# Forget-gate attention in the last two mixers: the weighing moved one unit later in the order of the engines

## The edit

On TensorE, the order behind an item that carries unit u was: turn u-1, scores u, weigh u-1. It becomes: weigh u-2, scores u, turn u-1. The last weighing gets a place of its own behind item 54. On VectorE, the order was: shift u, (masks and centring), normalise u, take u-1. It becomes: normalise u-1, take u-2, shift u, (masks and centring). ScalarE keeps its order: copy u-1, then exponential u. Buffers and semaphores stay as they are.

```diff
+        LAST_WEIGHED = 54
+
...
                 u = UNIT_BEHIND.get(at)
                 if u is not None:
-                    if u:
-                        turn(u - 1)
+                    if u >= 2:
+                        weigh(u - 2)
                     if u < UNITS2:
                         scores(u)
                     if u:
-                        weigh(u - 1)
+                        turn(u - 1)
+                if at == LAST_WEIGHED:
+                    weigh(UNITS2 - 1)
                 if then:
                     event(*then)
...
                 if 24 <= at < 29:
                     chunk_scaled(at - 24)
+                if u:
+                    normalise(u - 1)
+                    if u >= 2:
+                        take(u - 2)
+                if at == LAST_WEIGHED:
+                    take(UNITS2 - 1)
                 if u is not None and u < UNITS2:
                     shift(u)
...
                 if then and then[0] == "mean":
                     centre(then[1])
-                if u is not None and u < UNITS2:
-                    normalise(u)
-                if u:
-                    take(u - 1)
                 for e in (first, then):
                     if e and e[0] == "square":
                         finish_group(e[1])
```

## What the kernel has to compute

```python
def fox_attention(q, k, v, logf):      # q, k, v: (B, L, H, Dh); H = 8, Dh = 64, L = 528
    c = jnp.cumsum(logf, axis=1).transpose(0, 2, 1)
    def attend(q_blk, c_q, q_pos, k_, v_, c_k, k_pos):
        s = jnp.einsum('bhqd,bhkd->bhqk', q_blk, k_) * scale
        s = s + c_q[..., :, None] - c_k[..., None, :]
        s = jnp.where(k_pos[None, :] <= q_pos[:, None], s, -jnp.inf)
        p = jax.nn.softmax(s, axis=-1)
        return jnp.einsum('bhqk,bhkd->bhqd', p, v_)
...
proj = jnp.einsum('bld,dc->blc', xn, w_in)     # queries, keys, values and gates of all heads
```

## Baseline

| | before |
|---|---|
| median of 3 runs | 3531.85 us |
| lowest and highest | 3528.3 and 3537.35 us |
| the profiled execution | 3539.27 us, its span 3537.2 us |
| TensorE matmul busy | 3431.5 us (97%) |
| VectorE busy | 1629.6 us (46%) |
| ScalarE busy | 1194.4 us (34%) |
| GpSimd busy | 1164.0 us (33%) |
| granted TensorE clock, mean | 0.99 |

### One profiled run, no edit

How to read it: one execution, slowest core, us unless ns; L and a number is a source line. 1 busy time by engine, 2 the same in 40 slices (tenths; PEclk the granted TensorE clock), 3 DMA queues, 4 the chain that set the end, 5 groups by cost and what they waited for, 6 DMA issues and landing times.

```text
span 3537.2 us, 60646 instructions
## 1 busy us (share of the span) xinstructions
PE 3431.5 (97%) x24330; PEld 2996.5 (85%) x24330; DVE 1629.6 (46%) x2808; ACT 1194.4 (34%) x1860; POOL 1164.0 (33%) x805
## 2 busy tenths in 40 slices
PE   8999989999999999999999999999999999999998
PEld 6778788888888888788888889879999998778887
DVE  5967645555211222776741245556312455563121
ACT  4544433333111111454432223364212233542122
POOL 1221122213222233222344453224544532245453
PEclk9999999999999999999999999999999999999999
DMA  5310000002422411111222222112222221122222
GB/s 233 114 66 31 32 2 2 14 29 86 167 91 100 172 66 59 54 48 44 72 92 99 95 98 76 48 49 73 89 95 89 94 74 49 49 78 96 94 100 90
DMA packets 65449, 274.70 MB, mean 78 GB/s; under 512 B 9840, under 2 KB 10992, under 8 KB 62064
## 3 DMA queue, kind: packets, MB, share of 16 engines
q1 hardware_dynamic: 61280, 268.53, 21.4%
q10 hardware_dynamic: 3984, 3.53, 0.3%
HBM read 269.93 MB, written 2.10 MB: 77 GB/s over the span
## 4 chain that ended last, share of the span: by engine, by line
issue 51%; PE 22%; POOL 18%; DVE 6%; ACT 1%; POOLq 0%; PEld 0%; PEldq 0%; DVEq 0%; ACTq 0%
POOL w_lo L387 18%; PE ps L404 10%; PE ps L1557 3%; DVE arena L1845 1%; DVE arena L1831 1%; PE ps L503 1%; PE ps L2086 1%; PE ps L2094 1%; PE ps L2102 1%; PE ps L1640 1%; DVE arena L1901 0%; PE ps L1618 0%; POOLq L382 0%; PE ps L1628 0%; DVE arena L1850 0%
## 5 line engine op out<-in xcount | busy, mean ns | idle before, releaser
L387 POOL TENSOR_TENSOR w_lo<-raw,w_hi 128x512 fp32r<-128x512 f32 (+1 forms) x760 | 1102.7, 1472 | 2139.8 <-ACT w_hi L327 2139.8
L327 ACT CAST w_hi<-raw 128x1024 fp32r<-128x1024 f32 (+1 forms) x380 | 419.9, 1105 | 1583.4 <-PE ps L404 1262.3
L404 PE MATMUL ps<-act_hi,w_hi 128*128 128x512 f32 (+2 forms) x2048 | 578.8, 337 | 9.3 <-POOL w_lo L387 3.7
L404 PE MATMUL ps<-act_lo,w_hi 128*128 128x512 f32 (+2 forms) x2048 | 576.5, 336 | 0.0
L404 PE MATMUL ps<-act_hi,w_lo 128*128 128x512 f32 (+2 forms) x2048 | 576.1, 336 | 0.0
L404 PEld LDWEIGHTS ps<-act_hi,w_hi 128*128 128x128 f32 x2048 | 359.9, 188 | 63.4 <-issue 23.5
L404 PEld LDWEIGHTS ps<-act_hi,w_lo 128*128 128x128 f32 x2048 | 362.2, 188 | 41.8
L404 PEld LDWEIGHTS ps<-act_lo,w_hi 128*128 128x128 f32 x2048 | 362.1, 188 | 40.8
L404 PE MATMUL ps<-ff_hi,w_hi 128*128 128x512 f32 (+2 forms) x1056 | 297.1, 335 | 0.0
L404 PE MATMUL ps<-ff_hi,w_lo 128*128 128x512 f32 (+2 forms) x1056 | 297.1, 335 | 0.0
L404 PE MATMUL ps<-ff_lo,w_hi 128*128 128x512 f32 (+2 forms) x1056 | 296.9, 335 | 0.0
(11 more groups left out here) (493 smaller groups left out, 6084.6 us busy)
## 6 DMA issues: line engine op xcount, KB each, us to landing
raw<-in_gu SPq DMA_DIRECT2D x176, 512.0 KB, 3.5
arena<-in_ada SPq DMA_DIRECT2D x24, 2048.0 KB, 8.5
raw<-in_dn SPq DMA_DIRECT2D x64, 704.0 KB, 4.0
raw<-in_in SPq DMA_DIRECT2D x56, 512.0 KB, 3.5
raw<-in_even_in SPq DMA_DIRECT2D x28, 512.0 KB, 3.5
raw<-in_odd_in SPq DMA_DIRECT2D x24, 512.0 KB, 3.5
raw<-in_out SPq DMA_DIRECT2D x16, 512.0 KB, 3.5
raw<-in_even_out SPq DMA_DIRECT2D x8, 512.0 KB, 3.5
```

The source lines that it names most:

```text
L327: act.copy(w_hi[:, j, 0:cols], raw[:, j, 0:cols]).then_inc(s["hi_ready"], 1)
L387: ins = pool.tensor_tensor(w_lo[:, j, c], raw[:, j, c], w_hi[:, j, c].bitcast(F32), ALU.subtract)
L404: mm = pe.matmul(ps[:, 2 * j + b, 0:cn], wt[:, j, w], acts[:, k, c0:c0 + cn], start=(k == 0 and wt is w_hi and acts is hi), stop=(k == kt ...
```

## Measured

The kernel needs nearly the same time, 0.31% more.

The changed kernel takes 3544.47 us (median of 11 runs), the kernel before 3534.73 us (median of 11): the ratio is 1.0031, with a 95% interval from 1.0021 to 1.004. It is slower by about 10 us.

A forecast was written before the change was run, and what follows sets the result against it. TensorE, nearly always busy with the projection's products, bounds the kernel; other engines matter only where it waits. 13 us won against 10 lost gives about 3 us gain, called no change: 3530 us, range 3515 to 3546.

The forecast's parts named there:

- 13 us won in plain units: Transposes start near 3052.6, where the weighing before started at 3053.07: about 0.5 us won in some 13 units a layer.
- 10 us lost in four items a layer: Items following 37, 45, 49 and 50: a 1.75 us reciprocal on VectorE delays eviction, turning 0.5 gain into about 1.25 loss.
- 6.4 us had been counted on: TensorE's plain weighings waiting for ScalarE's copy, 13 waits over both layers: 6.4 us of the 11 us that can be won.
- The late eviction that it read from the trace: VectorE: a square group's 1.75 us reciprocal just before the next eviction makes that start late, at 3048.76.
- the new order of TensorE costs by itself: Follow-up rival: TensorE's later weighing and later events themselves cost; ratio about 1.002 to 1.003; no chance given.
- The forecast's own way to a slower kernel: Exponentials queue behind later copies: some 18 waits of 1.25 us against 16 gains of 0.5, 14 us more; slower 0.23.

## Afterwards

### Why the prediction was wrong

An item is one block of the projection's products on TensorE, and a unit is a piece of the attention that runs behind an item. The forecast was 3530 us with a range of 3515 to 3546: no change, as a balance of 13 us won in plain units against 10 us lost in four items a layer that follow a group norm's squares. Measured were 3544.47 us against 3534.73: a small gain was forecast, and a small loss came. That the time lies inside the range is owed to the width of the range.

**The main cause.** VectorE now normalises the last unit only after it has evicted the item that TensorE has just ended, and TensorE's transposes wait for it. At items 38, 46, 50 and 51 the last step of a group norm, which waits for a root from ScalarE, stands in front of that eviction. TensorE's four largest losses in each layer come from there: 22.1 us in the two layers, 18.1 without the work that merely moved there. All other items won 17.9 us, or 13.9 without that work. In and after these waits TensorE's granted clock fell (means of 0.98 and 0.96 in the two projections, 0.99 and 0.98 before), and the products of the items took 5.1 us longer. With the group's step done one item later, and nothing else altered, the changed kernel took 3526.57 us, a ratio to the kernel before of 0.9977 in place of 1.0031.

**Right: the gains and the place of the loss.** Weighing an older unit takes ScalarE's copy off TensorE's path: the weighing no longer waits for it, where 6.4 us had been counted on. The gains of 13.9 us, without moved work, are about the 13 forecast. The four items that the forecast named are the ones that lost most; smaller losses of 0.6 us a layer, behind items 31 and 44, it did not name.

**The step that failed: a loss of 1.25 us in each of the four items, 10 us in all.** It counted one reciprocal on VectorE, 1.75 us, less the gain of 0.5. Measured were 18.1 us. Items 38 and 50 lost 1.1 and 1.3 us each, close to the forecast, but 46 and 51 lost 2.7 to 4.1 (of that, 1.5 us at 46 come from a decay event that waits longer). The reciprocal does not start when the item ends. It waits for the root, and on ScalarE the root stands behind the copy, a table load, two exponentials and another table load. Behind item 50 VectorE waited 3.96 us for it, and only then came 1.85 for the reciprocal, 0.65 for the scaling, the eviction and the normalising. In the kernel before, items 46 and 51 were already evicted 2.9 to 3.0 us after their last product had begun, against 0.3 in a plain item. That cost no transposes then, since their unit had been normalised earlier; the forecast put the normalising behind this delay without pricing the whole of it. The late eviction that it read from the trace was of another item, the one behind item 43, which carries no unit.

The change also made the delay longer, and made one at items 38 and 50, where there had been none. The transposes now come last behind an item, so ScalarE's copy, and the root behind it, start later: in the first layer, behind item 50 the copy began 4.2 us after the item's last product had begun, in place of 0.5, and behind item 37 2.8 us in place of 1.6. Behind item 37 TensorE besides ended the next item 1.5 us earlier, since its weighing no longer waits and is smaller. So the eviction of item 38, 0.4 us after its last product before, came after 2.8. The decay events behind items 38, 44 and 46, rows that the attention's shifts need, wait for the same roots: 5.3 us, where 0.9 us had been. Waits that the forecast counted as won came back one engine further on.

Each table load takes 1.28 us in the trace. The Trainium skill's page ScalarE: Activation LUTs, section What ACT_TABLE_LOAD costs, gives 1283 ns, which the trace agrees with, and a drain of about 1380 ns more, which it does not show: behind item 50 the load starts 0.02 us after the copy ends, and the exponential 0.02 us after the load ends.

**Left out: the clock.** The forecast put the cost of TensorE's clock at nothing. In the longest wait TensorE started no matmul for 4.1 us, and the granted clock of the 6 us that followed was 0.50, the lower level of 1.2 GHz. The Trainium skill's page TensorE: Matmul & The Clock Gate, Part 1, says that the clock follows how busy the array has lately been, which agrees with this trace. With dummy matmuls in the waits, and the waits as long as they were, the ratio fell from 1.0031 to 1.0011. That is 7.7 us less in the products, of which 2.6 had been lost in the kernel before as well, so about half of the loss came by way of the clock. But the clock is the second link: with the group's step moved away, and no dummies, it stood at 0.99.

**The rivals.** That the new order of TensorE costs by itself is refuted: with VectorE normalising in the old place and the take right behind the eviction, the kernel took 3528.04 us, a ratio of 0.9989 (0.998 to 0.9998). With VectorE's new order alone, and TensorE's as before, it took 3595.39 us in one run: the late normalising costs 61 us where nothing covers it. Neither half can be judged without the other. The forecast's own way to a slower kernel, late normalising in half of the units for 3546 us, came near the time by luck: 14 transposes waited, 19.6 us in all, but moving the group's step in the four items took 12.3 us of that away.

Not tried: moving the decay events' wait for the root, and both repairs together.

### What to carry to other kernels

When a reorder takes one engine's wait off the path, follow what that engine now reaches earlier, and what it now releases later: it may only meet the same slow chain at the next place, here ScalarE's table loads and the group norm behind them. Before a step is put behind an in-order engine's other work, price the whole queue in front of it, with that queue's own waits, in the worst items and not in a typical one. An engine that is already late in the trace of before costs nothing as long as nobody waits for it; look for that lateness before you make somebody wait. And a wait of TensorE should be priced with the clock that follows it.

### What the runs showed of the hardware

An idle TensorE cost more than its wait: after 4.1 us in which no matmul started, the 28 matmuls of the next 6 us ran at a granted clock of 0.50. Dummies in the four waits of each layer, twelve (24 matmuls in the trace, 2.94 us) in the longest, kept the mean clock of the second projection at 0.99 in place of 0.96. A dummy in float32, 128 columns wide, is two matmuls in the trace and took about 0.22 us. Longer dummies (6, 7, 10 and 26), which ran on past the waits, gave nothing: that kernel took 3545.26 us.
